# Sparse attention's value products turned around: values stationary, exponentials moving, normalised before the transposes

**Profile.** How to read it: one execution, slowest core, us unless ns; L and a number is a source line. 1 busy time by engine, 2 the same in 40 slices (tenths; PEclk the granted TensorE clock), 3 DMA queues, 4 the chain that set the end, 5 groups by cost and what they waited for, 6 DMA issues and landing times.

```text
span 1242.9 us, 17085 instructions
## 1 busy us (share of the span) xinstructions
PE 1239.0 (100%) x6634; PEld 1061.2 (85%) x6634; DVE 957.8 (77%) x1377; ACT 722.1 (58%) x1023; POOL 422.0 (34%) x338
## 2 busy tenths in 40 slices
PE   9999999999999999999999999999999999999999
PEld 8988788888888889888888888888988888888887
DVE  6875667677887478986878888986898597888895
ACT  7755545376765365577836555546457674655552
POOL 0010012039892069377420112008746750012100
PEclk9999999999999999999999999999999999999999
DMA  9753334555555448644554554465855454555442
GB/s 360 274 195 136 136 119 169 173 199 187 197 179 201 170 170 267 214 155 176 175 210 175 183 190 162 176 220 185 289 180 193 154 174 165 203 183 190 162 166 114
DMA packets 39008, 233.75 MB, mean 188 GB/s; under 512 B 4752, under 2 KB 5392, under 8 KB 13072
## 3 DMA queue, kind: packets, MB, share of 16 engines
q1 hardware_dynamic: 38928, 232.67, 53.4%
HBM read 225.31 MB, written 1.05 MB: 182 GB/s over the span
## 4 chain that ended last, share of the span: by engine, by line
PE 100%; DVE 0%; issue 0%; POOL 0%; POOLq 0%
PE ps L657 19%; PE ps L564 18%; PE ps L566 18%; PE ps L565 18%; PE ps L662 10%; PE ps L569 6%; PE ps L583 2%; PE ps L625 1%; PE ps L624 1%; PE ps L623 1%; PE ps L725 1%; PE ps L1209 1%; PE ps L700 0%; PE ps L893 0%; PE ps L810 0%; PE ps L811 0%
## 5 line engine op out<-in xcount | busy, mean ns | idle before, releaser
L1299 ACT ACTIVATE whi<-raw 128x2048 fp32r<-128x2048 f32 (+1 forms) x212 | 400.2, 1891 | 115.0 <-PE ps L566 101.5
L2052 DVE TENSOR_TENSOR wlo<-raw,whi 128x2048 fp32r<-128x2048 f32 x168 | 388.0, 2315 | 90.0 <-ACT whi L1299 89.3
L1885 POOL TENSOR_TENSOR wlo<-raw,whi 128x512 fp32r<-128x512 f32 x176 | 229.1, 1337 | 88.6 <-ACT whi L1299 85.6
L657 PE MATMUL ps<-hh,whi 128*128 128x512 f32 x1056 | 255.8, 391 | 0.0
L657 PEld LDWEIGHTS ps<-hh,whi 128*128 128x128 f32 x1056 | 193.0, 188 | 36.5
L564 PE MATMUL ps<-whi,hh 128*128 128x512 f32 (+1 forms) x504 | 201.3, 399 | 0.0
L566 PE MATMUL ps<-whi,hh 128*128 128x512 f32 (+1 forms) x504 | 195.5, 388 | 0.0
L565 PE MATMUL ps<-wlo,hh 128*128 128x512 f32 (+1 forms) x504 | 195.1, 387 | 0.0
L1857 POOL TENSOR_TENSOR st<-st,sm 128x1 f32<-128x1 f32 (+2 forms) x28 | 45.2, 1614 | 391.5 <-DVE st L2106 228.0
L662 PEld LDWEIGHTS ps<-hh,wlo 128*128 128x128 f32 x1056 | 137.8, 191 | 6.7
L662 PE MATMUL ps<-hh,wlo 128*128 128x256 f32 x1056 | 139.8, 282 | 0.0
(11 more groups left out here) (348 smaller groups left out, 2061.6 us busy)
## 6 DMA issues: line engine op xcount, KB each, us to landing
raw<-in_w SPq DMA_DIRECT2D x202, 1024.0 KB, 4.9
raw<-in_w SPq DMA_DIRECT2D x12, 256.0 KB, 6.7
gain<-in_bias SPq DMA_DIRECT2D x12, 256.0 KB, 5.0
kst<-kh SPq DMA_DIRECT2D x16, 128.0 KB, 2.8
qst<-qh SPq DMA_DIRECT2D x16, 128.0 KB, 2.3
raw<-in_w SPq DMA_DIRECT2D x2, 560.0 KB, 10.8
x<-in_x SPq DMA_DIRECT2D x4, 256.0 KB, 5.7
gain<-in_rows SPq DMA_DIRECT2D x2, 512.0 KB, 5.6
```

The lines of the kernel that those rows point to most:

```text
L657: pe.op.matmul(o[:, :], wh[:, k, c], t.hh[:, k, :, :], start=k == 0, stop=False, skip_group_check=True)
L1299: act.op.activation(t.whi[i % NHI][:, c], t.raw[i % NRAW][:, c], ACT.Copy).then_inc(*at("act_hi", ("hi", i)))
L1885: pool.op.tensor_tensor(t.wlo[i % NRAW][:, half(k)], t.raw[i % NRAW][:, half(k)], t.whi[i % NHI][:, half(k)].bitcast(F32), ALU.subtract).t ...
L2052: dve.op.tensor_tensor(t.wlo[i % NRAW][:, c], t.raw[i % NRAW][:, c], t.whi[i % NHI][:, c].bitcast(F32), ALU.subtract).then_inc(*at("dve_lo ...
```

**Old kernel.**

| | before |
|---|---|
| median of 3 runs | 1244.72 us (1244.35 to 1245.98) |
| span of the profiled execution | 1242.9 us |
| TensorE busy | 1239.0 us, 100% |
| VectorE busy | 957.8 us, 77% |
| ScalarE busy | 722.1 us, 58% |
| GpSimd busy | 422.0 us, 34% |
| granted TensorE clock | 1.000 |
| TensorE on the chain that ended last | 100% |
| attention's units: starts of the first transpose and of the last value product | 94.5 and 164.8 us |
| TensorE busy, 95 to 170 us | all of it |
| VectorE, ScalarE, GpSimd busy, 95 to 170 us | 45.3, 36.7, 0.0 us |

**Task.**

```python
def nsa_attention(q, k_cmp, v_cmp, k_slc, v_slc, k_win, v_win, gates, ...):
    ...
    s_cmp = jnp.einsum('bshgd,bchd->bhgsc', qg, kc).astype(jnp.float32) * scale
    ...
    p_cmp = masked_softmax(s_cmp, mask_cmp)
    o_cmp = jnp.einsum('bhgsc,bchd->bshgd', p_cmp.astype(vc.dtype), vc)
    ...
    p_win = masked_softmax(s_win, jnp.asarray(win_mask)[None, :, None, None])
    o_win = jnp.einsum('bnhgqk,bnkhd->bnqhgd', p_win.astype(vb.dtype), vb).reshape(B, S, H, G, dh)
    ...
    o = g[..., 0:1] * o_cmp + g[..., 1:2] * o_slc + g[..., 2:3] * o_win
    return o.reshape(B, S, NSA_HEADS * dh)

# in the block
        y_a = o_a @ w_nsa_branch[layer]
```

**Modification.** The value products take the values as the stationary operand (128 x 64) and the turned exponentials as the moving one (128 columns). The units alternate between the two groups, and the value products of two units run in turn into partitions 0 to 63 (first group) and 64 to 127 (second group) of one bank, on top of the compressed branch, both token branches summed in the bank. The result is turned already, so the eight transposes of `oa` are gone, and `Tm` and `oa` with them. As tokens then lie along the columns, gate over row sum is applied before: VectorE computes the factor per unit, GpSimd multiplies `Ex` with it, and the transposes wait for GpSimd. The compressed probabilities are scaled on VectorE. ScalarE copies the first half's result to `o0` and rounds both halves into `oah`; VectorE forms `oal`. `ET` has four buffers instead of two. The host permutes the rows of the branch's weight to the new order of heads.

```diff
@@ -339,9 +339,8 @@
     t.Ex = [at(f"Ex{i}", n0 + (16.5, 18.5, 14.5)[i], [128, 2, S]) for i in range(3)]
-    t.ET = [at(f"ET{i}", n0 + 20.5 + 2 * i, [128, 4, 128]) for i in range(2)]
-    t.oa = [at(f"oa{i}", n0 + 24.5 + 2 * i, [128, 512]) for i in range(2)]
-    t.Tm = at("Tm", n0 + 28.5, [128, 512])
+    t.ET = [at(f"ET{i}", n0 + 20.5 + 2 * i, [128, 4, 128]) for i in range(4)]
+    t.o0 = at("o0", n0 + 28.5, [128, 4, 128])
     t.Sw = at("Sw", n0 + 30.5, [128, 2, 16, 32])
@@ -846,7 +845,7 @@
 
-    units = [(tt, hd) for tt in range(2) for hd in range(8)]
+    units = [(tt, 4 * gr + j) for tt in range(2) for j in range(4) for gr in range(2)]
@@ -865,8 +864,10 @@
         if tt:
-            pe.wait_ge(*on("Tm", 7))
-        product(t.ob[:, :], t.cpT[:, :], t.VC[:, :, :], names=[("o cmp", tt)])
+            pe.wait_ge(*on("o0 out"))
+        for j in range(4):
+            product(t.ob[:, j * 128:j * 128 + 128], t.VC[:, 2 * j:2 * j + 2, :].rearrange("p a d -> p (a d)"), t.cpT[:, :],
+                    j == 0, False)
         yield
@@ -886,7 +887,7 @@
         nk = units[u][0] + 1
-        pe.wait_ge(*on("exp", u))
+        pe.wait_ge(*on("Ex scaled", u))
         pe.wait_ge(*on("cpT out", units[u][0]) if u % 8 == 0 else on("ET", u - 1))
@@ -895,16 +896,18 @@
     def values(u):
+
         tt, hd = units[u]
-        gr, nk = hd // 4, tt + 1
-        pe.wait_ge(*on("ET", u))
-        if u % 4 == 0:
-            pe.wait_ge(*on("oa cmp", tt) if u % 8 == 0 else on("Tm", u - 1))
+        j, nk = hd % 4, tt + 1
+        for v in (u - 1, u):
+            pe.wait_ge(*on("ET", v))
         for a in range(2):
             for k in range(nk):
-                product(t.ob[:, ((hd % 4) * 2 + a) * 64:((hd % 4) * 2 + a) * 64 + 64], t.ET[u % 2][:, a * nk + k, :],
-                        t.qkv[k][:, 896 + 256 * a + 64 * gr:896 + 256 * a + 64 * gr + 64], k == 0, k == nk - 1,
-                        [("pv", u)] * (a == 1 and k == nk - 1))
+                for gr in range(2):
+                    last = a == 1 and k == nk - 1
+                    product(t.ob[64 * gr:64 * gr + 64, j * 128:j * 128 + 128],
+                            t.qkv[k][:, 896 + 256 * a + 64 * gr:896 + 256 * a + 64 * gr + 64],
+                            t.ET[(u - 1 + gr) % 4][:, a * nk + k, :], False, last, [("pv", u)] * (last and gr))
@@ -918,7 +921,7 @@
                     probs_turned(s - 2)
-                if 8 * tt <= s - 3:
+                if 8 * tt <= s - 3 and s % 2 == 0:
                     values(s - 3)
@@ -943,6 +946,8 @@
                     pe.wait_ge(*on("orr", k - 2))
+                if k == 1:
+                    pe.wait_ge(*on("o lo", 1))
                 product(b[:, 0:256], t.STt[k % 2][:, 0:128], t.vr[0][:, vs])
@@ -956,8 +961,6 @@
             yield 2
-            if hd == 0:
-                heads_turned("oaT", t.oa, 4, lambda tt: ("oa", tt))
             yield 1
@@ -969,7 +972,7 @@
     for tt in range(2):
-        pe.wait_ge(*on("free", ("oaT", tt, 0)))
+        pe.wait_ge(*on("o lo", tt))
     short_rows("ya0", t.oah, t.oal)
@@ -1501,9 +1504,9 @@
         act.wait_ge(*on("ExT", u))
-        if u >= 2:
-            act.wait_ge(*on("pv", u - 2))
-        act.op.activation(t.ET[u % 2][:, 0:n, :], t.tp[:, 0:n * 128].rearrange("p (k s) -> p k s", k=n),
+        if u >= 4:
+            act.wait_ge(*on("pv", (u - 4) | 1))
+        act.op.activation(t.ET[u % 4][:, 0:n, :], t.tp[:, 0:n * 128].rearrange("p (k s) -> p k s", k=n),
                           ACT.Copy).then_inc(*at("act_out", ("ET", u)))
@@ -1525,6 +1528,18 @@
                     ret_turned("kr", 1)
+            if tt == 0:
+                act.wait_ge(*on("pv", 7))
+                act.op.activation(t.o0[:, :, :], t.ob[:, :].rearrange("p (k s) -> p k s", k=4), ACT.Copy).then_inc(
+                    *at("act_out", ("o0 out",)))
+
+    def o_upper():
+
+        act.wait_ge(*on("pv", 15))
+        act.op.activation(t.oah[:, :, tok(1)], t.ob[:, :].rearrange("p (k s) -> p k s", k=4), ACT.Copy).then_inc(
+            *at("act_small", ("o hi", 1)))
+        act.wait_ge(*on("o0 out"))
+        act.op.activation(t.oah[:, :, tok(0)], t.o0[:, :, :], ACT.Copy).then_inc(*at("act_small", ("o hi", 0)))
@@ -1546,7 +1561,7 @@
     weave(nsa(), back)
-    heads_upper("oaT", 4, t.oah)
+    o_upper()
@@ -1899,6 +1914,13 @@
             *at("pool_small", ("kr", "rot", tt)))
+    wq = st[:, 448:480].rearrange("p (t h a) -> p t h a", t=2, a=2)
+    for u in range(16):
+        tt, hd = u // 8, u % 2 * 4 + u % 8 // 2
+        e = t.Ex[u % 3][:, :, 0:128 * (tt + 1)]
+        pool.wait_ge(*on("factor", u))
+        pool.op.tensor_tensor(e, e, bc(wq[:, tt, hd, :], [128, 2, 128 * (tt + 1)], 2), ALU.mult).then_inc(
+            *at("pool_small", ("Ex scaled", u)))
     for k in range(4):
@@ -2342,19 +2364,16 @@
         dve.op.tensor_tensor(r, r, gates[:, tt, :, 0], ALU.mult).then_inc(*at("dve_small"))
+        dve.op.tensor_tensor(t.cs[:, :, :], t.cs[:, :, :], bc(m01, [128, 8, 15], 1), ALU.mult).then_inc(*at("dve_small"))
+        await_own()
         if tt:
             dve.wait_ge(*on("cpT", 0))
-        dve.op.tensor_tensor(t.cp[:, :].rearrange("p (h c) -> p h c", h=8), t.cs[:, :, :], bc(m01, [128, 8, 15], 1),
+        dve.op.tensor_tensor(t.cp[:, :].rearrange("p (h c) -> p h c", h=8), t.cs[:, :, :], bc(r, [128, 8, 15], 2),
                              ALU.mult).then_inc(*at("dve_small", ("cp", tt)))
...
         yield 2
-        dve.wait_ge(*on("o cmp", tt))
-        await_own()
-        dve.op.tensor_tensor(t.oa[tt][:, :].rearrange("p (h d) -> p h d", h=8),
-                             t.ob[:, :].rearrange("p (h d) -> p h d", h=8), bc(r, [128, 8, 64], 2),
-                             ALU.mult).then_inc(*at("dve_out", ("oa cmp", tt)))
@@ -2365,33 +2384,20 @@
         n = 2 * (units[u][0] + 1)
-        copied([("ET", u)], t.ET[u % 2][:, 0:n, :], t.tp[:, 0:n * 128].rearrange("p (k s) -> p k s", k=n),
-               ("ExT", u), *([("pv", u - 2)] if u >= 2 else []))
+        copied([("ET", u)], t.ET[u % 4][:, 0:n, :], t.tp[:, 0:n * 128].rearrange("p (k s) -> p k s", k=n),
+               ("ExT", u), *([("pv", (u - 4) | 1)] if u >= 4 else []))
 
...
 
-    def values(u):
+    def factor(u):
 
         tt, hd = units[u]
-        hs = slice(hd - 3, hd + 1)
+        f = wq[:, tt, hd, :]
         dve.wait_ge(*on("exp", u))
-        dve.op.reciprocal(wq[:, tt, hs, :], lw[:, tt, hs, :]).then_inc(*at("dve_small"))
+        dve.op.reciprocal(f, lw[:, tt, hd, :]).then_inc(*at("dve_small"))
         await_own()
-        dve.op.tensor_tensor(wq[:, tt, hs, :], wq[:, tt, hs, :], gates[:, tt, hs, 1:3], ALU.mult).then_inc(
-            *at("dve_small"))
-        await_own()
-        dve.wait_ge(*on("pv", u))
-        dve.op.tensor_tensor(heads_of(t.Tm[:, :]), heads_of(t.ob[:, :]),
-                             bc(wq[:, tt, hs, :].rearrange("p h a -> p (h a)"), [128, 8, 64], 2), ALU.mult).then_inc(
-            *at("dve_out", ("Tm", u)))
-        dst = heads_of(t.oa[tt][:, (hd - 3) * 64:(hd + 1) * 64])
-        four = t.Tm[:, :].rearrange("p (h a d) -> p h a d", h=4, a=2)
-        await_own("dve_out")
-        dve.op.tensor_tensor(dst, dst, four[:, :, 0, :], ALU.add).then_inc(*at("dve_small"))
-        await_own()
-        dve.op.tensor_tensor(dst, dst, four[:, :, 1, :], ALU.add).then_inc(
-            *at("dve_small", *([("oa", tt)] * (hd == 7))))
+        dve.op.tensor_tensor(f, f, gates[:, tt, hd, 1:3], ALU.mult).then_inc(*at("dve_small", ("factor", u)))
@@ -2400,8 +2406,8 @@
                     probs_out(s - 2)
-                if 8 * tt <= s - 3 and (s - 3) % 4 == 3:
-                    values(s - 3)
+                if 8 * tt <= s - 1 < 8 * tt + 8:
+                    factor(s - 1)
                 if s < 8 * tt + 8:
@@ -2420,6 +2426,8 @@
 
+    for tt, src in ((1, t.ob[:, :].rearrange("p (k s) -> p k s", k=4)), (0, t.o0[:, :, :])):
+        lower([("o lo", tt)], t.oal[:, :, tok(tt)], src, t.oah[:, :, tok(tt)], ("o hi", tt))
     mv = st[:, 128:144].rearrange("p (h t c) -> p h t c", h=4, t=2)
@@ -2444,8 +2452,6 @@
             yield 2
-            if hd == 0:
-                heads_lower("oaT", 4, t.oal, t.oah)
             if 0 <= k < 4:
@@ -2914,6 +2920,8 @@
         w = arrays[name][layer]
+        if name == "w_nsa_branch":
+            w = w.reshape(2, 4, 64, D).transpose(1, 0, 2, 3).reshape(512, D)
         b = w[k0 * 128:(k0 + kk) * 128, :][:, np.asarray(cs)]
@@ -2952,7 +2960,7 @@
     put("m01", seen.astype(f).reshape(2, 128, 16).transpose(1, 0, 2))
-    put("bm", (np.arange(120)[:, None] // 15 == np.arange(8)[None, :]).astype(f))
+    put("bm", (np.arange(120)[:, None] // 15 == np.array([0, 4, 1, 5, 2, 6, 3, 7])[None, :]).astype(f))
     put("w2k", np.tile(a["cmp_w2_k"][0].reshape(2, 128, 1, 64), (1, 1, 2, 1)).transpose(1, 0, 2, 3))
```

**Predicted.** TensorE was taken to bound the stage: 4.4 us from value products and 0.9 from transposes, some 5.3 us less, against about 2.7 us of stalls, net 2.6 us faster: 1242.1 us, range 1239.3 to 1246.0.

**Outcome.** Run time stayed within half a per cent, up by 0.24%.

The new kernel took 1247.36 us (median of 12 runs, 1246.75 to 1248.07) against 1244.41 us of the kernel before on the same chips (12 runs, 1243.64 to 1245.98). The ratio is 1.0024, 95% interval 1.0016 to 1.0032: about 3 us slower. The span of the profiled execution is 1246.7 us (1242.9 before).

The account below looks back on a forecast made before the run.

Parts of the forecast that it names:

- TensorE bounds this stage: Attention stage: TensorE busy throughout at full granted clock, other engines partly idle; sum is TensorE time removed plus waits added.
- The value products turned around free 4.4 us: Value products, 96 passes: 9.9 us before, 5.5 us with 128 columns streamed and alternating column halves; about 4.4 us freed.
- The cost of a further pass: Turned value products: 0.055 to 0.06 us per pass of 128 columns, taking the two column halves to overlap.
- The cost before: Value products before the change: about 0.103 us per pass, read from one second-half head, applied to all 96 passes.
- The eight transposes free 0.9 us: Transposes of the attention's output dropped: eight at 0.11 us each, 0.9 us of TensorE saved.
- In the first half steps are longer and operations half as long: no stall.: First token half: the factor and GpSimd multiply ahead of the transposes cost TensorE no stall.
- Second half, 2.7 us of stalls: Second token half: TensorE waits for factor and GpSimd multiply ahead of the transposes, about 2.7 us summed.
- The terms named there: Second-half stalls: last head about 2 us, one more head meeting a split 1 us or so, others a few tenths each.
- The strongest way to the other side: VectorE holds off GpSimd for most second-half heads: eight further us give 1250, half of that 1246; no separate chance.

**Why the prediction was wrong.**

The change made the kernel slower mainly because VectorE's factor, on which GpSimd's multiply and then TensorE's transposes wait, stands in VectorE's program behind a weight split of 2.29 us. The exponentials of one head were ready at 98.22 us, their factor, begun at 103.19, was ready at 103.35, and TensorE, which had run without a gap before, stood still until 104.10. All waits for the scaled exponentials together cost 5.5 us by the traces and 5.2 by the times, 3.9 of them in the first token half, more than the 3.7 us that the change saved. With the multiply and its wait left out the kernel took 1241.96 us, against 1247.36 for the new kernel and 1244.24 to 1244.41 for the kernel before. With the factor alone moved ahead of the split it took 1244.80 us, and of the first half's loss 3.4 us were gone. A second loss of 1.0 us came from the order in which the projections take their banks.

Point by point:

- **"TensorE bounds this stage", and a wait put into its order costs its full length.** Right: the gaps in TensorE's starts ahead of and behind the transposes add up to about 5.6 us, and leaving the multiply out gave back 5.5 us at the end of the attention. Nothing was absorbed.
- **The value products turned around free 4.4 us.** This term was mis-sized; 2.9 us were measured. The transposes and value products of a pair of heads took 1.16 us of TensorE in the first half and 2.50 in the second before, and take 1.04 and 1.90 where no stall falls into them, four pairs in each half (0.90 and 0.14, 1.55 and 0.35 us from start to next start). The cost of a further pass was estimated rightly, at 0.055 to 0.06 us against 0.054. The cost before was counted a little high: 0.103 us for each of 96 passes, where the first half's four take 0.36 us. The larger part is a fixed cost that had no term. A group of 8 passes with its two transposes takes 0.90 us, 0.33 us more than the 0.14 us of two transposes with no products behind them and 8 passes at 0.054; a group of 16 with its four takes 1.55, 0.34 more than 0.35 and 16 passes. This is paid eight times, and partly made up for, since two transposes took 0.22 us before. In the first half, where a group has only 8 passes, the turn saves 0.12 us per pair of heads. "TensorEngine Tiling (Array Packing)" in the Trainium skill, section "Key Properties", says that a change of the tiling mode drains the engine. The fixed third of a microsecond fits that, but no run separates it.
- **The eight transposes free 0.9 us.** Right: 0.8 us.
- **"In the first half steps are longer and operations half as long: no stall."** This is the step that failed. The first half lost 3.9 us to waits. The argument compared the lengths of the new operations with the length of the step; it did not follow the factor to its place in VectorE's order. The split ahead of it waits for ScalarE, so VectorE was idle for 2.76 us, in the last 1.9 of which the exponentials were finished and their factor stood behind the split; then the split itself took 2.29 us.
- **Second half, 2.7 us of stalls.** In kind right (split, copy, factor, multiply, transposes of the last head, TensorE on again at 165.65 us), in size too large: 1.6 us in all. About 0.8 us of it stands ahead of the last head, where 2 had been forecast, and no other head's gap is longer than 0.4, where 1 had been forecast for one of them. The terms named there, 2 us, 1 us and a few tenths each for the rest, also add up to more than the 2.7 that went into the sum.
- **The strongest way to the other side, GpSimd held off by VectorE's splits.** It did not happen in this kernel: no multiply took over 1.04 us, as none started while a split ran. (Two splits started in the last 0.1 and 0.2 us of a multiply.) It did happen once the factor was moved right behind the row maximum: two of the eight multiplies of the second half started just behind a split and took 3.03 us each. "GPSIMD Engine Reference" in the Trainium skill, section "Architecture", has GpSimd's reads and writes on a port that it shares with VectorE; the 1.04 and 3.03 us agree with that.
- **Not in the sum at all: the ring of banks.** The projections take their banks in turn from a ring of four. Dropping the transposes also dropped two draws from it, so that every later projection stood two banks off and the first product of the feed-forward part had to wait 0.88 us for a bank that VectorE was still adding from. The effect was taken to be nothing without a look at who uses the ring. Turning the ring on by two, with no instruction added, took the time from 1244.80 to 1243.59 us in the kernel with the early factor. Not in the sum either: VectorE's one more operation for the compressed probabilities, 0.3 us (its transpose came at 81.85 us against 80.88, with 0.64 of that being the start).

The sum with measured terms: 2.9 and 0.8 us saved, 5.5 us of waits, 1.0 us for the bank, 0.3 us for the compressed branch: 3.1 us slower, and 2.95 were measured.

**What to carry to other kernels.**

A new link between engines is priced by its place in each engine's program, not by its length: look at what stands ahead of it there and what that waits for. Here the two operations of the factor take 0.3 us and started 5 us after what they wait for, behind a split that itself waited. Put such small operations right behind what feeds them, where an idle gap is; then check what now runs beside the next engine's work. And when a change removes a user of a rotating buffer, all later users move: turn the rotation on by as many, or look at the first waits behind the change, however far away.

**What the runs showed of the hardware.**

- f32 products whose stationary operand is 64 wide, sent in turn to the two column halves, cost 0.054 us for each further pass of 128 streamed columns, against 0.10 us on a stationary operand 128 wide. Each group of them costs a further third of a microsecond or so: 8 passes with two transposes ahead took 0.90 us, where 8 passes at that price are 0.43 and two transposes alone 0.14.
- GpSimd's multiply of 128 x 512 in place took 1.04 us where it started with no split running and 3.03 us beside VectorE's split of 2.29 us; that of 128 x 256 took 0.61 us, and 2.61 us in the one place where, with the factor moved right behind the row maximum, it started beside a split.
